# State-space output matrices made on GpSimd during the attention part and passed through device memory

### What does this kernel compute?

```python
hn = rms_norm(h, ln1_g); proj = hn @ w_in + b_in          # q | k | v | u
attn = sliding_window_gqa(q, k, v, sinks)                 # window 128, 8 query heads, 2 kv heads
# state-space heads: 32 groups x 64 complex states x 16 channels
dt = exp(log_step)[:, None]; lam_bar = exp(lam * dt); b_bar = ((lam_bar - 1) / lam)[..., None] * b_c
bu = einsum('gpc,blgc->blgp', b_bar, u)
states = associative_scan(lam_bar, bu)
y = gelu(einsum('gcp,blgp->blgc', c_c, states).real + d_skip * u)
ssm = y * sigmoid(y @ w_glu + b_glu)
h = h + concat(rms_norm(attn), rms_norm(ssm)) @ w_out
h = h + conv_ffn(rms_norm(h, ln2_g))                      # up, causal conv(3), SwiGLU, down
out = rms_norm(h, lnf_g)
```

### What was edited?

GpSimd makes `CL` in eleven pieces of three groups (the last of two): six in the steps of tiles 26 to 31, two in attention slot 0 and one in each of slots 1 to 3. SyncE stores each to device memory (`cl_d`), between its loads of x. The heads load `CL` and both halves of `LY2` from there. `pw[0]` is read in place, so its copy `pwk` is gone. Quarter 0's arguments are made on VectorE, and VectorE copies `Kt` too.

```diff
 def order():                                  # the plan
+            if i > ND + 1:                    # ND = 24
+                yield "cl", i - ND - 2
...
-            if a == 12:
-                yield "keep", 0
+            if a == 0:
+                yield "cl", 6
+            if a < 4:
+                yield "cl", 7 + a
...
 # GpSimd
+            if step == "cl":
+                g, num = CLC[n]
+                x1, x2, x3 = (t[:, 0:num * 144]... for t in (X1q, X2q, CLq[n % 2]))
+                if n == 0:
+                    e.wait_ge(*end("cl_in"))
+                    e.wait_ge(*at("prep_v", "pw0"))
+                    e.tensor_scalar(cs1, cs1, sgn[:, 0:1], -1.0, ALU.mult, ALU.mult)
...
+                e.tensor_tensor(x1, *cl_factors(n, 0), ALU.mult).then_inc(*up("cl_a", n))
+                e.tensor_tensor(x2, *cl_factors(n, 1), ALU.mult).then_inc(*up("cl_b", n))
...
+                if n >= 2:
+                    e.wait_ge(*at(f"cl_out{n % 2}", n - 2))
+                e.tensor_tensor(x3, x1, x2, ALU.subtract).then_inc(*up("cl_x", n))
 # SyncE, between the loads of x
+            for c in range(11):
+                if t == (ND + 8 + c if c < 6 else (39, 39, 41, 43, 45)[c - 6]):
+                    e.wait_ge(*at("cl_x", c))
+                    e.dma_start(out=cl_d[:, g:g + num, :], in_=CLq[c % 2]...)
 # SyncE, start of the heads
-        for dst, src in ((cs1, cs1_d), (cs2, cs2_d)):
-            e.dma_start(...).then_inc(*up("cl_in", "all", 16))      # now at tile 10
-        e.wait_ge(*at("cl", 3))
+        e.dma_start(out=CL, in_=cl_d).then_inc(*up("cl", "all", 16))
         for r in (0, 64):
-            e.dma_start(out=LY2[r:r + 64], in_=CL[64 - r:128 - r, :, 16:144])
+            e.dma_start(out=LY2[r:r + 64], in_=cl_d[64 - r:128 - r, :, 16:144])
 # ScalarE, start of the heads
-        turns(0)
         decays(0)
         waves(0)
-        for g4 in range(8):
-            e.activation(Kt[0:16, g4 * 4:(g4 + 1) * 4, :], ps[4 + g4 % 4]..., AF.Copy)
 # VectorE, start of the heads
-        for c in range(4):
-            e.tensor_tensor(X1c, *cl_factors(c, 0), ALU.mult)
-            e.tensor_tensor(X2c, *cl_factors(c, 1), ALU.mult)
-            if c == 0:
-                angles(e, 0)
-            e.tensor_tensor(CL[:, 8 * c:8 * c + 8, :]..., X1c, X2c, ALU.subtract)
+        for j in range(8):
+            e.tensor_scalar(C1[0][:, j, :], jcol, t8[:, j:j + 1], None, ALU.mult)
+        e.tensor_scalar(S1[0], C1[0], MAGIC, None, ALU.add)
+        angles(e, 0)
+        for g4 in range(8):
+            e.wait_ge(*at("kt", g4))
+            e.tensor_copy(Kt[0:16, g4 * 4:(g4 + 1) * 4, :], ps[4 + g4 % 4]...)
 # TensorE
         def toeplitz(g4):
-            e.wait_ge(*at("cl", g4 // 2))
+            e.wait_ge(*at("cl", "all"))
```

More of the change, by code:

```diff
@@ L55 @@
 z_tp z_act z_vec z_edge acc rope_in0 rope_in1 rope_a rope_b rope_add v_out v_tiles
-prep_v prep_a lb_b lb_a lb_x lb_tp lb pw_keep
+prep_v prep_a lb_b lb_a lb_x lb_tp lb
 score sel sinkc neg expo rden pT pt0 pt1 pv att att_sq att_tp att_mix
 acol ars ars_inv
-cl_in cl_b cl_a cl ly2 kt kt_out t_zero t_put
+cl_in cl_b cl_a cl_x cl_out0 cl_out1 cl ly2 kt kt_out t_zero t_put
 arg magic ang sin absv cos decay coef bu_pre pre swap state st_copy bu rot_v rot_sum scan rot y_acc dsk_lo diag gelu g_out g_outb y_in y_in0 y_in1 y_in2 y_in3 y_bf y_bf1
@@ L65 @@
 PH_A = ("bias_q w_vec w_pool sq ln rstd hn hn_tp hnT u_acc u_out z_tp z_act z_vec z_edge acc rope_a rope_b rope_add v_out v_tiles "
-        "prep_v prep_a lb_b lb_a lb_x lb_tp lb pw_keep score sel sinkc neg expo rden pT pt0 pt1 pv att att_sq "
+        "prep_v prep_a lb_b lb_a lb_x lb_tp lb cl_b cl_a cl_x cl_out0 cl_out1 score sel sinkc neg expo rden pT pt0 pt1 pv att att_sq "
         "att_tp att_mix").split()
-PH_P = "cl_b cl_a cl ly2 kt kt_out t_zero t_put".split()
+PH_P = "cl ly2 kt kt_out t_zero t_put".split()
 PH_C = "y_acc gelu w_out warm y_bf y_bf1 g_out g_outb".split()
@@ L125, in build_program @@
     hs_d = nc.dram_tensor("hs", [QT, D], F32, kind="Internal").ap()
+    cl_d = nc.dram_tensor("cl", [128, G, 144], BF, kind="Internal").ap()
     gs_d = nc.dram_tensor("gs", [128, G, NJ], F32, kind="Internal").ap()
@@ L239, in build_program @@
     block(2, 1)
+    block(1, 1)
+    X1q, X2q = (f32(nm, 432) for nm in ["X1q", "X2q"])
+    block(3, 1)
+    cs1, cs2 = (f32(nm, 512).rearrange("p (g c) -> p g c", g=G) for nm in ["cs1_s", "cs2_s"])
+    block(2, 1)
     m9 = [f32(f"m9{i}", G * 9).rearrange("p (g t) -> p g t", g=G) for i in range(2)]
+    CLq = [bf(f"CLq{i}", 432) for i in range(2)]
+    assert top[0] <= R_Z + 8 * 1024
     SSM_IN = [(pr["lre"], lre_d), (pr["lim"], lim_d), (pr["dt"], lstep_d)] + [
@@ L258, in build_program @@
     assert top[0] <= 53215, top[0]
-    pwk = (X1[:, 0:G * 9].rearrange("p (g t) -> p g t", g=G), X1[:, 512:512 + G * 9].rearrange("p (g t) -> p g t", g=G))
     top[0] = R_K
@@ L271, in build_program @@
     LY2 = bf("LY2", G * 128).rearrange("p (g n) -> p g n", g=G)
-    cs1, cs2 = (f32(nm, 512).rearrange("p (g c) -> p g c", g=G) for nm in ["cs1_s", "cs2_s"])
     tm1 = [f32(f"tm1{i}", 512).rearrange("p (g j) -> p g j", g=2) for i in range(2)]
@@ L283, in build_program @@
     assert top[0] <= 53215, top[0]
[L285 to L288, removed]
     top[0] = R_A + 2 * 2064
@@ L518, in lb_factors @@
                 (bt, bt2)[second][:, gs, :].unsqueeze(2).to_broadcast([128, 8, 8, 16]))
+    CLC = [(3 * c, min(3, G - 3 * c)) for c in range(11)]
     def cl_factors(c, second):
-        gs = slice(c * 8, c * 8 + 8)
-        return (pwk[second][:, gs, :].unsqueeze(3).to_broadcast([128, 8, 9, 16]),
-                (cs1, cs2)[second][:, gs, :].unsqueeze(2).to_broadcast([128, 8, 9, 16]))
+        g, n = CLC[c]
+        return (pw[0][second][:, g:g + n, :].unsqueeze(3).to_broadcast([128, n, 9, 16]),
+                (cs1, cs2)[second][:, g:g + n, :].unsqueeze(2).to_broadcast([128, n, 9, 16]))
     def yq(g, n):
@@ L529, in angles @@
     def angles(e, k):
-        e.wait_ge(*at("magic", k))
+        if k > 0:
+            e.wait_ge(*at("magic", k))
         e.scalar_tensor_tensor(C1[k % 2], S1[k % 2], MAGIC, C1[k % 2], ALU.subtract, ALU.subtract).then_inc(*up("ang", k))
@@ L942, in half_by_tokens @@
             e.activation(ybq[3][:, 0:1024].rearrange("p (j t) -> p j t", t=8), by_token(z3)[:, 0:128, :], AF.Copy).then_inc(*up("y_bf", "last"))
-        turns(0)
         decays(0)
         waves(0)
-        for g4 in range(8):
-            e.wait_ge(*at("cl", 3))
-            e.wait_ge(*at("kt", g4))
-            e.activation(Kt[0:16, g4 * 4:(g4 + 1) * 4, :], ps[4 + g4 % 4][0:16, :].rearrange("p (g n) -> p g n", g=4),
-                         AF.Copy).then_inc(*up("kt_out", g4))
         for k in range(4):
@@ L1282, in dve @@
                     e.wait_ge(*at("lb_x", 3))
+                    e.wait_ge(*end("cl_out0"))
+                    e.wait_ge(*end("cl_out1"))
                 if n == 24:
-                    e.wait_ge(*end("pw_keep"))
+                    e.wait_ge(*at("lb_x", 11))
                 e.wait_ge(*at("z_tp", n))
@@ L1308, in dve @@
             e.wait_ge(*end(s))
-        e.wait_ge(*end("cl_in"))
-        e.tensor_scalar(cs1, cs1, sgn[:, 0:1], -1.0, ALU.mult, ALU.mult).then_inc(*up("cl_a", "sign"))
-        e.wait_ge(*at("cl_a", "sign"))
-        for c in range(4):
[L1314 to L1317, removed]
-            if c == 0:
-                angles(e, 0)
-            e.wait_ge(*at("cl_a", c))
-            e.wait_ge(*at("cl_b", c))
-            e.tensor_tensor(CL[:, 8 * c:8 * c + 8, :].rearrange("p g (t c) -> p g t c", t=9), X1c, X2c, ALU.subtract).then_inc(*up("cl", c))
+        for j in range(8):
+            e.tensor_scalar(C1[0][:, j, :], jcol, t8[:, j:j + 1], None, ALU.mult).then_inc(*up("ang", ("arg", j)))
+        e.wait_ge(*at("ang", ("arg", 7)))
+        e.tensor_scalar(S1[0], C1[0], MAGIC, None, ALU.add).then_inc(*up("ang", "magic"))
+        e.wait_ge(*at("ang", "magic"))
+        angles(e, 0)
+        for g4 in range(8):
+            e.wait_ge(*at("kt", g4))
+            e.tensor_copy(Kt[0:16, g4 * 4:(g4 + 1) * 4, :], ps[4 + g4 % 4][0:16, :].rearrange("p (g n) -> p g n", g=4)).then_inc(*up("kt_out", g4))
         def earlier(k):
@@ L1521, in pool @@
                 e.tensor_tensor(xb[n % 2], X1.rearrange("p (g n) -> p g n", g=8), X2.rearrange("p (g n) -> p g n", g=8), ALU.subtract).then_inc(*up("lb_x", n))
[L1522 to L1525, removed]
+            if step == "cl":
+                g, num = CLC[n]
+                x1, x2, x3 = (t[:, 0:num * 144].rearrange("p (g t c) -> p g t c", g=num, t=9) for t in (X1q, X2q, CLq[n % 2]))
+                if n == 0:
+                    e.wait_ge(*end("cl_in"))
+                    e.wait_ge(*at("prep_v", "pw0"))
+                    e.tensor_scalar(cs1, cs1, sgn[:, 0:1], -1.0, ALU.mult, ALU.mult).then_inc(*up("cl_a", "sign"))
+                    e.wait_ge(*at("cl_a", "sign"))
+                if n > 0:
```

(21 more changed lines are left out.)

### What did one profiled run look like?

The page is one execution under the profiler, slowest core; times in us unless marked ns, Lnnn a source line. Parts: engine busy times, 40 slices in busy tenths (PEclk is TensorE's granted clock), DMA queues, the critical chain, the costliest instruction groups (busy, mean ns, idle before and its releaser), DMA issues.

```text
span 1149.1 us, 19041 instructions; the slowest of 8 cores (1139.8 to 1149.1 us)
## 1 busy us (share of the span) xinstructions
PE 908.8 (79%) x5484; PEld 484.2 (42%) x5542; DVE 802.0 (70%) x1296; ACT 610.5 (53%) x1228; POOL 446.2 (39%) x367
## 2 busy tenths in 40 slices
PE   3699998577776234444578889999999999999997
PEld 1365443244443212222134445555555555544443
DVE  3567767588886869986558978888888888522222
ACT  3675440388885666754544556666666666411111
POOL 0714453366620814552560005656555555200000
PEclk9899999699998556665789989999999999999999
DMA  8942482366690223338405642222322233133332
GB/s 249 313 143 87 126 175 64 74 166 166 170 205 13 49 27 74 74 100 210 132 1 176 235 175 112 111 111 111 111 111 111 111 111 128 56 126 112 112 111 90
DMA packets 52453, 141.87 MB, mean 123 GB/s; under 512 B 14760, under 2 KB 19368, under 8 KB 49136
## 3 DMA queue, kind: packets, MB, share of 16 engines
q1 hardware_dynamic: 45856, 127.81, 34.2%
q0 software_dynamic: 6496, 12.85, 6.7%
HBM read 128.50 MB, written 20.99 MB: 130 GB/s over the span
## 4 chain that ended last, share of the span: by engine, by line
PE 59%; DVE 15%; issue 9%; DMA 9%; ACT 4%; SPq 2%; POOL 1%; DVEq 1%; ACTq 0%; POOLq 0%
PE psum L789 27%; PE psum L815 13%; PE psum L557 5%; PE psum L590 4%; DMA xt<-xw 4%; PE psum L763 3%; DVE ptb L1267 2%; DMA wstD<-wout 1%; DMA rst<-ropes 1%; DVE xr L1429 1%; PE psum L565 1%; ACT hnb L833 1%; SPq L1622 1%; DVE xr L1431 1%; DMA gs<-Zp 1%
## 5 line engine op out<-in xcount | busy, mean ns | idle before, releaser
L789 PE MATMUL psum<-hn2T,wub 128*128 128x412 bf16 (+1 forms) x1760 | 310.2, 340 | 1.3 <-ACT hn2T L1016 1.3
L789 PEld LDWEIGHTS psum<-hn2T,wub 128*128 128x128 bf16 x1760 | 172.7, 98 | 138.2 <-issue 4.5
L1455 DVE SCALAR_TENSOR_TENSOR accv<-psum,cw_s,accv 128x410 f32<-128x410 f32 (+1 forms) x220 | 140.9, 640 | 54.2 <-ACT accv L1034 53.9
L1573 POOL TENSOR_TENSOR actT<-accg,accv 128x410 bf16<-128x410 f32 (+1 forms) x110 | 116.2, 1058 | 111.3 <-ACT accg L1039 111.0
L815 PE MATMUL psum<-wdb,actT 128*128 128x512 bf16 x689 | 151.2, 379 | 0.8
L1455 DVE SCALAR_TENSOR_TENSOR accg<-psum,cw_s,accg 128x410 f32<-128x410 f32 (+1 forms) x220 | 139.9, 636 | 4.6 <-ACT accg L1034 4.5
L557 PE MATMUL psum<-winu,hnT 128*128 128x512 bf16 x486 | 123.2, 396 | 20.2 <-ACT hnT L851 12.9
L1034 ACT ACTIVATE accv<-psum,cb_s,cw_s 128x410 f32<-128x410 f32 (+1 forms) x110 | 76.3, 693 | 76.0 <-PE psum L789 71.0
L815 PEld LDWEIGHTS psum<-wdb,actT 128*128 128x128 bf16 x704 | 68.9, 98 | 83.0
L1034 ACT ACTIVATE accg<-psum,cb_s,cw_s 128x410 f32<-128x410 f32 (+1 forms) x110 | 76.3, 693 | 31.8 <-PE psum L789 29.5
L590 PE MATMUL psum<-hnT,winq 128*128 128x512 bf16 (+2 forms) x431 | 86.7, 354 | 6.3 <-DVE tA L1107 5.9
(11 more groups left out here) (241 smaller groups left out, 1538.2 us busy)
## 6 DMA issues: line engine op xcount, KB each, us to landing
xt<-xw SPq DMA_DIRECT2D x64, 512.0 KB, 5.9
wus<-wup SPq DMA_DIRECT2D x22, 1024.0 KB, 7.0
wds<-wdown SPq DMA_DIRECT2D x22, 512.0 KB, 4.9
hnT<-xc POOLq DMA_DIRECT2D x40, 256.0 KB, 5.6
xr<-xo SPq DMA_DIRECT2D x16, 512.0 KB, 4.2
hs<-xr SPq DMA_DIRECT2D x16, 512.0 KB, 2.7
hr<-hs SPq DMA_DIRECT2D x16, 512.0 KB, 4.3
out<-ob SPq DMA_DIRECT2D x16, 512.0 KB, 2.9
```

The lines of the kernel that those rows point to most:

```text
L789: ins = e.matmul(ps[(2 * k + gv) % 8][:, 0:n + 2], wgt[:, dc, gv * 128:(gv + 1) * 128], hn2T[:, dc, t0:t0 + n + 2], start=(dc == 0), stop= ...
L1455: e.scalar_tensor_tensor(a, ps[(2 * k + gv) % 8][:, 1 - i:n + 1 - i], cw3[:, ch, 1 - i:2 - i], a, ALU.mult, ALU.add).then_inc(*up("tap", ( ...
L1573: e.tensor_tensor(actT[:, fc, t0:t0 + n], accg[k % 3][:, 0:n], accv[k % 3][:, 0:n], ALU.mult).then_inc(*up("act_out", k))
```

### How long did it take before?

| what | value |
|---|---|
| time, median of 3 | 1151.66 us |
| the profiled execution's own time | 1150.69 us |
| its span on the slowest core | 1149.1 us |
| busy: PE / DVE / ACT / POOL | 908.8 / 802.0 / 610.5 / 446.2 us |
| chain that ended last: PE / DVE / issue / DMA | 59% / 15% / 9% / 9% |
| start of the heads: `TT` memset on POOL, `turns(0)` on ACT, issue of the `cs` loads | 372.86, 372.67, 372.88 us |
| the last of quarter 0's `waves` ends on ACT | 389.3 us |
| eight `Kt` copies, 16x512 each, on ACT | 3.93 us |
| VectorE from quarter 0's first coefficient (395.65 us) to the second pair's sum (412.21 us) | 16.56 us |

### What was predicted before the run?

The prediction took the kernel, where the change acts, to be bound by a chain of latencies, not a busy engine. 12 us won in the heads less 1 lost in attention gave 11 us: 1140.7 us, range 1135.5 to 1147.5.

### Faster or slower?

New time over old: 1.0041, so close to no change.

The changed kernel takes 1157.4 us (median of 9 runs) against 1154.05 us of the kernel before, run beside it (the nine include the three of the table above): ratio 1.0041, 95% interval 1.0024 to 1.0057, so 4.7 us slower. The ratio leaves out one slow run of the changed kernel (1273.95 us, four of its cores at a granted clock of 0.78 and not 0.91). The means of the other runs are 1157.8 and 1153.1 us; the two medians are 3.4 us apart. The forecast was 11 us faster. The profiled execution took 1155.42 us.

The account below looks back on a forecast made before the run.

Parts of the forecast that it names:

- 12 us won in the heads: State-space heads: with CL loaded at once, quarter 1's angles start at 406.4 us and not 418.56, 12 us earlier.
- 1 lost ahead of them: Attention part: GpSimd gets eleven more pieces, for a loss of about 1 us.
- quarter 0's arguments, whole turns and sines: Heads, from about 372.9 us: VectorE makes quarter 0's arguments and angles to about 380; ScalarE's waves end near 387.
- The `TT` transfers: Heads: the DMAs of TT take 13.1 us from first issue to landing, again, landing at 401 us and not 413.
- the forecast left it 1.9 us of that: Heads: VectorE reaches its wait near 404.5 us, and quarter 1's angles start at 406.4.
- a piece fits into GpSimd's idle time: Attention slots: a piece of 432 columns costs about 2.7 us, GpSimd idles 3.48 us in an early slot; fits barely.
- spills a little: Attention slot 0: with two pieces, it spills a little past GpSimd's idle time; attention part's loss about 1 us.
- The way to the other side: Ten slots: pieces delay xb and rotary sums and slow VectorE, 1.5 us each, 15 lost against 12; 1155 us; slower 0.04.

### Why was the prediction wrong?

The forecast was 1140.7 us, from 12 us won in the heads and 1 lost ahead of them; the kernel took 1157.4, 4.7 us slower than before. The main cause of the outcome: the part ahead of the state-space heads became 15.5 us longer (the heads start at 384.3 us and not 368.8, medians of eight cores), where the forecast had put 1 us, and that outweighs the 11.9 us that the heads gained. It is made of separate losses, three of which were taken back one at a time.

**The heads' gain was right in size.** The forecast was 12 us from the heads' start to quarter 1's angles, because `CL` is loaded ready-made; measured 45.0 to 33.1. That it agrees to 0.1 us is in part luck, since two steps missed with opposite signs. On core 4 quarter 0's arguments, whole turns and sines took 17.0 us from the start and not 14, since the first argument of 258 columns took 3.2 us while GpSimd's memset ran (the other seven 0.34 to 0.38). The `TT` transfers took 11.4 us from first issue to landing (399.25 to 410.64), not the 13.1 of the forecast (13.2 before). The bound also changed: before, VectorE sat idle 6.35 us for arguments that waited for `TT`, and the forecast left it 1.9 us of that; now it has no idle time ahead of quarter 1's angles and is the chain itself.

**The step that failed is that the attention part would lose about 1 us because a piece fits into GpSimd's idle time.** It was drawn from GpSimd's 3.48 us of idle time in a slot. A piece did take less than that, 3.1 us (the forecast had 2.7), but idle time of the engine that takes the work says nothing of what cost here.

- **What VectorE does meanwhile, 5.0 us and about 2 more.** In tiles 26 to 31 VectorE prepares the powers of the factors with chains of small operations on two SBUF tensors, and those that met one of GpSimd's stood until it was done: 0.19 us became 2.38, and 9.0 us in all. With the six pieces cut to 16 columns each and all their waits and stores kept (most of 18 groups' output matrices left out), the stretch from tile 24 to slot 0 fell from 89.7 to 84.0 us (84.7 before), and the kernel took 1152.01 us. The 2.1 us of slots 2 and 3 are read from the trace alone: one factor's multiplication on VectorE took 2.32 and 1.74 us and not 1.22 (core 4; 2.1 us in both slots together as the median of the cores).
- **What stands behind the piece on the same engine, 5.9 us.** In slot 0 two pieces, 3.1 us each, stood ahead of GpSimd's issue of the transfers that TensorE's u products need; TensorE waited 10.71 us and not 5.49 on core 4 (8.9 and 3.9 as medians of the cores). With the two pieces put behind the issue, slots 0 and 1 fell from 27.6 to 22.2 us (21.7 before), and the kernel took 1153.07 us. The forecast spoke of slot 0 as one that "spills a little", and never looked at what the spill holds up.
- **Two loads moved to an earlier place, 2.3 us.** The forecast did not price them. Ahead of x tile 10 the 512 KB of the output matrices' factors came where the DMA engines were 97% busy; moved to tile 24, into a stretch at 32%, they cost nothing to be seen (tile 9 to 24 fell from 74.3 to 71.5 us, tile 24 to slot 0 stayed at 90.0 against 89.7; 1155.63 us).

With the loads moved and the two pieces put behind the issue, and nothing left out, the kernel took 1150.89 us, 0.9962 [0.9944, 0.9979] of the kernel before, 4.4 us less by six timed runs. So two of the losses lay in the places that the work was given, and not in the idea; the forecast 11 us were not reached.

**The way to the other side was named, with its price near the truth and its weight far off.** It had pieces slow VectorE "by shared access in ten slots, by 1.5 us each", 15 us in all and a time of 1155, and got 4 chances in 100. The loss was 15.5, so the likeness of the two sums is luck: some 7 of it came by that way, 5 of them in the tiles ahead of the slots, and the rest by order. Nothing in the profile before excluded it: it was a matter of which VectorE operations stand in those tiles, and no row of them was read.

What stays open: with both moves together the heads start at 379.2 us, where the two losses added up would give 375.6. The stretches of the two moves gave 7.3 us back, and 2.1 were lost again ahead of tile 9 (0.4), from tile 24 to slot 0 (1.1) and behind slot 4 (0.6), for reasons that one trace does not show. The 2.1 us of slots 2 and 3 were not tried by a run, and neither were both moves together with the pieces away from tiles 26 to 31.

### What carries over to other kernels?

When work is moved to an engine with idle time, ask three things ahead of the sum: which operations of the partner engine run in that window and whether they can run beside it, what stands behind the moved work in the same engine's order (a transfer's issue above all), and what stands behind its loads in the queue. Put the moved work behind the issues of its slot, not ahead of them (27.6 us became 22.2 here). Stretches where VectorE reads PSUM, and not two SBUF tensors, look like the better neighbours, since such operations kept their 0.75 us; no run here moved the pieces there. A tiny operation can pay as much as a large one: one of 32 columns, 0.19 us by itself, waited for two of GpSimd's.

### What did the runs show of the hardware that was not expected?

- A VectorE operation of 32 columns with two SBUF inputs, 0.19 us alone, took up to 2.39 us beside GpSimd's operations; rotary operations with one input in PSUM kept their 0.75 us.
- A memset on GpSimd, which reads nothing, held up a VectorE operation of one SBUF tensor and a scalar: 258 columns of float32 took 3.2 us, to the memset's end, and 0.34 to 0.38 us after it. Put one step later, the 3.51 us memset made the operation of 2064 columns behind the arguments take 4.61 us, not 1.24: 3.52 to the memset's end and 1.09 after it. The same page and section of the Trainium skill (SBUF — State Buffer, "Who interferes with whom") says that copies, casts and `tensor_scalar` can enter a mode that takes both ports, and then contend with GpSimd; both traces agree.
- Moving the memset did not end the conflict, it chose another victim: the stretch to quarter 1's angles took 33.8 us, against 33.3.
